# Scores of two groups issued together, transposes one step ahead, three gate and up tiles carried over

### Which function is being tuned?

```python
def block(qblk):                       # gqa_attention: 8 query heads, 2 kv heads, head_dim 64
    sc = jnp.einsum('bqkgd,bskd->bkgqs', qblk, k).astype(jnp.float32) * scale
    p = jax.nn.softmax(sc, axis=-1).astype(v.dtype)
    return jnp.einsum('bkgqs,bskd->bqkgd', p, v)

def swiglu(h, w_gate, w_up, w_down):
    return (jax.nn.silu(h @ w_gate) * (h @ w_up)) @ w_down

for l in range(DEPTH):                 # reference
    h = rmsnorm(x, g_pre_mix[l])
    m = hybrid_mixer(h, ...)           # Fourier, spatial gating, attention; then y @ w_out[l]
    x = x + rmsnorm(m, g_post_mix[l])
    h = rmsnorm(x, g_pre_ffn[l])
    f = swiglu(h, w_gate[l], w_up[l], w_down[l])
    x = x + rmsnorm(f, g_post_ffn[l])
```

### What was edited?

The planner issues the scores of two groups one behind the other, then the other work of both, then the values of two groups (in periods that have other work). A step of transposes is placed ahead of a down product, or of a gap, that stands before its reader. The last three of the 22 gate and up tiles of a block move to the start of the next period. On the SyncE queue the loads of the first two query blocks now stand ahead of four loads of gains.

```diff
--- before.py
+++ after.py
@@ -787,6 +787,7 @@
 LAG = 2
 NRING = 5
 T_MM = 0.24
+TAIL = 3
 PERIODS = NB + 2
 
 
@@ -795,9 +796,11 @@
     c, d = p - 1, p - 2
     steps = []
 
+    def ytr(i):
+        steps.append(("ytr", 4 * c + i, 0.6))
+
     def cproj(i):
         t = 4 * c + i
-        steps.append(("ytr", t, 0.6))
         for h in range(2):
             steps.extend([("cm", (t, h, k), 4 * T_MM) for k in (0, 4)])
 
@@ -808,26 +811,33 @@
     def htr(i):
         steps.append(("htr", 4 * c + i, 0.6))
 
+    def gate_up(b, f0, f1):
+        for f in range(f0, f1):
+            n = NFF * b + f
+            for kind in ("gate", "up"):
+                steps.extend([(kind, (n, k), 4 * T_MM) for k in (0, 4)])
+
     has_c, has_d = 0 <= c < NB, 0 <= d < NB
+    if has_d:
+        gate_up(d, NFF - TAIL, NFF)
     if has_c and has_d:
-        down(0), down(1), cproj(0), down(2), cproj(1), down(3), htr(0), cproj(2), down(4), htr(1)
-        cproj(3), down(5), htr(2), down(6), down(7), htr(3)
+        down(0), ytr(0), down(1), cproj(0), ytr(1), down(2), cproj(1), ytr(2), down(3), cproj(2), htr(0)
+        ytr(3), down(4), cproj(3), htr(1), down(5), htr(2), down(6), htr(3), down(7)
     elif has_c:
         steps.append(("gap", 0, 12.0))
-        cproj(0), cproj(1)
+        ytr(0), steps.append(("gap", 0, 1.5)), cproj(0)
+        ytr(1), steps.append(("gap", 0, 1.5)), cproj(1)
         for i in range(4):
             steps.append(("gap", 0, 8.0))
             htr(i)
             if i < 2:
-                cproj(i + 2)
+                ytr(i + 2), steps.append(("gap", 0, 1.5)), cproj(i + 2)
+        steps.append(("gap", 0, 1.5))
     elif has_d:
         for q in range(8):
             down(q)
     if has_c:
-        for f in range(NFF):
-            n = NFF * c + f
-            for kind in ("gate", "up"):
-                steps.extend([(kind, (n, k), 4 * T_MM) for k in (0, 4)])
+        gate_up(c, 0, NFF - TAIL)
     return steps
 
 
@@ -926,24 +936,27 @@
         others = other_steps(p)
         total = sum(s[2] for s in others)
         done, k = 0.0, 0
-        for s in range(128 if p < NB else 0):
-            i = 128 * p + s
-            v = i - LAG
+        batch = 2 if others else 1
+        for s in range(0, 128 if p < NB else 0, batch):
+            first = 128 * p + s
             begin = now
-            step("S", i, 0.25)
+            for i in range(first, first + batch):
+                step("S", i, 0.3)
+            v = first - LAG
             if NT < v and v % NT == 2:
                 due.append(v // NT - 1)
             finals()
-            goal = total * (s + 1) / 128 + (1.0 if v % NT == 0 else 0.0)
+            goal = total * (s + batch) / 128 + (1.0 if v % NT == 0 else 0.0)
             while k < len(others) and done + others[k][2] / 2 <= goal:
                 step(*others[k])
                 last[0] = others[k]
                 done += others[k][2]
                 k += 1
                 finals()
-            if v >= 0:
-                step("PV", v, 0.48)
-            now = max(now, begin + 0.95)
+            for v in range(first - LAG, first - LAG + batch):
+                if v >= 0:
+                    step("PV", v, 0.48)
+            now = max(now, begin + 0.95 * batch)
         for s in others[k:]:
             step(*s)
             last[0] = s
@@ -1098,11 +1111,12 @@
             e.dma_start(out=ring[u % NRING][:], in_=w).then_inc(g["w_ld"][u % NRING].sem, 16)
 
         def sp_E(e):
-            e.dma_start(out=gma[:], in_=pbcast(T["g_mix"][l, 512:1024])).then_inc(g["gain"][0].sem, 16)
-            e.dma_start(out=gpm[:], in_=pbcast(T["g_post_mix"][l])).then_inc(g["gain"][1].sem, 16)
-            e.dma_start(out=gpf[:], in_=pbcast(T["g_pre_ffn"][l])).then_inc(g["gain"][2].sem, 16)
-            e.dma_start(out=gpo[:], in_=pbcast(T["g_post_ffn"][l])).then_inc(g["gain"][3].sem, 16)
-            for kind, i in PLAN["SP"]:
+            for n_, (kind, i) in enumerate(PLAN["SP"]):
+                if n_ == 2:
+                    e.dma_start(out=gma[:], in_=pbcast(T["g_mix"][l, 512:1024])).then_inc(g["gain"][0].sem, 16)
+                    e.dma_start(out=gpm[:], in_=pbcast(T["g_post_mix"][l])).then_inc(g["gain"][1].sem, 16)
+                    e.dma_start(out=gpf[:], in_=pbcast(T["g_pre_ffn"][l])).then_inc(g["gain"][2].sem, 16)
+                    e.dma_start(out=gpo[:], in_=pbcast(T["g_post_ffn"][l])).then_inc(g["gain"][3].sem, 16)
                 if kind == "ldw":
                     sp_load_w(e, i)
                 elif kind == "ldq":
```

### What did one profiled run look like?

How to read it: one execution, slowest core, us unless ns; L and a number is a source line. 1 busy time by engine, 2 the same in 40 slices (tenths; PEclk the granted TensorE clock), 3 DMA queues, 4 the chain that set the end, 5 groups by cost and what they waited for, 6 DMA issues and landing times. The chain is left out here.

```text
span 5549.8 us, 76506 instructions; the slowest of 8 cores (5528.8 to 5549.8 us)
## 1 busy us (share of the span) xinstructions
PE 4681.4 (84%) x22472; PEld 1790.8 (32%) x22472; DVE 1771.0 (32%) x3029; ACT 3054.2 (55%) x4006; POOL 899.1 (16%) x1288
## 2 busy tenths in 40 slices
PE   4665399999999999999946644999999999999998
PEld 1321123333333333333423211233333333333333
DVE  4664202222222222223346642122222222222233
ACT  2433297666666666664133423976666666666641
POOL 2432201101010201011134422011010202010111
PEclk8775699999999999999967756999999999999999
DMA  5444322222222223222354353122222222232233
GB/s 111 98 98 110 74 49 98 79 100 96 85 95 88 99 77 103 75 101 88 116 118 100 92 116 79 38 101 80 99 96 85 91 94 95 74 106 75 101 100 104
DMA packets 172648, 511.02 MB, mean 92 GB/s; under 512 B 25120, under 2 KB 60064, under 8 KB 169120
## 3 DMA queue, kind: packets, MB, share of 16 engines
q1 hardware_dynamic: 160128, 452.65, 24.8%
q0 software_dynamic: 12128, 53.48, 6.3%
HBM read 454.68 MB, written 123.73 MB: 104 GB/s over the span
## 5 line engine op out<-in xcount | busy, mean ns | idle before, releaser
L1315 ACT ACTIVATE s_pt<-p_psS 128x1024 bf16<-128x1024 f32 x2048 | 2064.6, 1035 | 1176.4 <-PE p_psS L1181 1172.2
L1245 PE MATMUL p_psG<-s_h2T,s_ring 128*128 128x512 bf16 x5632 | 1399.5, 381 | 37.3 <-ACT s_h2T L1330 24.8
L1191 PE MATMUL p_psO<-s_pt,s_V 128*128 128x512 bf16 x4096 | 1228.4, 381 | 8.4 <-DVE s_oT L1355 8.4
L1181 PE MATMUL p_psS<-s_qT,s_kT 64*128 64x512 bf16 x4096 | 802.2, 387 | 74.8 <-DMA s_qT<-q_d 54.3
L354 PE MATMUL p_pz<-s_w_in,s_hT 128*128 128x512 bf16 x1536 | 484.7, 481 | 301.2 <-ACT s_hT L415 218.2
L1257 PE MATMUL p_psG<-s_w_d,s_aT 128*128 128x512 bf16 x2816 | 686.4, 380 | 7.4 <-DVE s_aT L1399 5.3
L1245 PEld LDWEIGHTS p_psG<-s_h2T,s_ring 128*128 128x128 bf16 x5632 | 464.8, 98 | 700.9 <-issue 286.7
L1392 DVE SCALAR_TENSOR_TENSOR s_th<-s_th,p_psG 128x512 f32<-128x512 f32 x352 | 241.7, 687 | 950.5 <-ACT s_th L1320 950.5
L1191 PEld LDWEIGHTS p_psO<-s_pt,s_V 128*128 128x128 bf16 x4096 | 370.6, 98 | 470.0 <-issue 97.5
L1181 PEld LDWEIGHTS p_psS<-s_qT,s_kT 64*128 64x128 bf16 x4096 | 203.6, 92 | 951.2 <-issue 951.2
L1399 DVE SCALAR_TENSOR_TENSOR s_aT<-s_th,p_psG 128x512 bf16<-128x512 f32 x352 | 241.9, 687 | 561.5 <-PE p_psG L1245 561.4
(11 more groups left out here) (110 smaller groups left out, 3363.5 us busy)
## 6 DMA issues: line engine op xcount, KB each, us to landing
s_ring<-wgu_d SPq DMA_DIRECT2D x352, 512.0 KB, 3.6
s_ring<-wo_d SPq DMA_DIRECT2D x64, 512.0 KB, 3.5
out<-s_xC SPq DMA_DIRECT2D x64, 512.0 KB, 2.6
s_xD<-out SPq DMA_DIRECT2D x64, 512.0 KB, 3.5
out<-s_xD SPq DMA_DIRECT2D x64, 512.0 KB, 2.6
wgu_d<-w_gu POOLq DMA_DIRECT2D x44, 512.0 KB, 5.7
s_xs<-x SPq DMA_DIRECT2D x32, 512.0 KB, 4.0
s_xC<-x SPq DMA_DIRECT2D x32, 512.0 KB, 3.6
```

The source lines that it names most:

```text
L1181: m = e.matmul(out=psS[i % 2][:, e_ * 512:(e_ + 1) * 512], lhsT=kT[64 * e_:64 * e_ + 64, kt * 128:(kt + 1) * 128], rhs=qT[b % 2][64 * e_:6 ...
L1191: m = e.matmul(out=psO[e_][:], lhsT=V[:, kt, e_:e_ + 2, :].rearrange("p a d -> p (a d)"), rhs=pt[i % 4][:, e_ * 512:(e_ + 1) * 512], start ...
L1245: m = e.matmul(out=bank(kind, n)[:], lhsT=w[:, a, kc, :], rhs=h2T[:, kc, :], start=(kc == 0), stop=(kc == 7))
L1315: e.activation(out=pt[i % 4][:], in_=psS[i % 2][:], func=AF.Exp, scale=0.125).then_inc(g["pt"].sem, 1)
```

### How long did it take before?

| what | value |
|---|---|
| timed runs, slowest core | 5993.2 us median of 3 (5569.8, 5993.2, 6199.95) |
| the profiled execution | 5551.34 us |
| its span on the slowest core | 5549.8 us (cores: 5528.8 to 5549.8) |
| mean granted TensorE clock | 0.921 of full speed |
| TensorE busy | 4681.4 us, 84% |
| ScalarE busy | 3054.2 us, 55% |
| VectorE busy | 1771.0 us, 32% |
| GpSimd busy | 899.1 us, 16% |
| stretch 1100 to 1300 us (phase E, layer 0) | TensorE busy 196.07 of 200 us, ScalarE 125.99, clock 1.00 |

### Faster or slower?

Run time went down by 4.5%.

The kernel after takes 0.9553 of the time of the kernel before (95% interval 0.9475 to 0.963): 4.5% faster. Its executions took 5332.42, 5338.28 and 5343.68 us; those of before, 5569.8 and 5606.22 us in the timed runs and 5551.34 us under the profiler. Both kernels also have executions in which some cores run at a lower granted clock and take some per cent longer (6199.95 and 5993.2 us before, 5544.44 us after); those are left out of every comparison here.

The account below looks back on a forecast made before the run. TensorE was taken to bound the kernel in the steady stretch of phase E. Turns 170, transposes 90 less 15, query loads 16 and carried tiles 5 sum to 266 us off 5551, near 5285 us, range 5200 to 5640.

Parts of the forecast that it names:

- the term of 170 us for turns: In phase E, dropping 448 visits a layer to the 64-row scores, 0.2 us each, saves 170 us in two layers.
- The term of 75 us for transposes issued ahead: Transposes ahead of their reader remove most waits for yT and h2T: 90 us in two layers, less 15 for shared-bank waits.
- The term of 16 us for early query loads: Query loads ahead of the gains shorten a wait of 26.9 us by some 8 us a layer, 16 in all.
- The carried tiles, 5 us: The same work done elsewhere gives perhaps 5 us where the scores have ended.
- The strongest way to the other side: Second scores of a pair wait for a late exp, 0.5 us in 896 pairs: 450 us, end 5735 us; slower 0.03.

### Why the prediction came out right, and where a term was off

The forecast was 5285 us against 5551 before, 266 us less, with 5200 to 5640 as the range. The measured spans are 5549.8 and 5342.1 us, 207.7 us less, a ratio of 0.963 (0.9553 by the timed runs). The direction was right and the chief mechanism holds; one term was too large and one too small, and these two misses partly cancel, which is luck.

**The main cause of the gain, and the term of 170 us for turns.** The change issues the scores of two groups one behind the other, so the array is turned from value matmuls on 128 rows to score matmuls on 64 rows and back half as often, 574 visits in place of 1022 in a layer, and each costs 0.20 us. It is shown by the kernel that keeps the rest of the change and its long stretches of other work, but visits the scores twice a batch: its TensorE is busy 247.1 us in a steady period, against 234.4 us with one visit, 12.7 us for 64 visits, where the forecast had 12.8 (0.20 to 0.22 us a visit, as the 234.4 us hold some 1.6 us lost to the low clock). The weight loads show the same. In the kernel before, the load for the scores starts at 1203.66 with the scores themselves (1203.67), while the load for the value matmuls starts at 1202.93, 0.21 us ahead of the first of them at 1203.14. The bracket of the second row says that the load stood idle for 0.42 us before it with no releaser in the profile:

```profile
1202.93 0.31 PEld L1191 LDWEIGHTS p_psO<-s_pt,s_V 128*128 128x128 bf16 x2
...
1203.66 0.10 PEld L1181 LDWEIGHTS p_psS<-s_qT,s_kT 64*128 64x128 bf16 x2 [0.42 <-issue]
```

The Trainium skill, page "TensorEngine Tiling (Array Packing)", section "Key Properties", says that changing the tiling mode, and not just the tile, drains TensorE. From the start of two values to the scores pass 0.53 us in the kernel before, and from there to the next work 0.32 us, where their columns alone take 0.43 and 0.21 us at the rate of the matmuls around them; this 0.1 us on each side of a visit, and its absence between two pairs of scores issued in a row (four values and four scores pass in 1.50 us, two visits of two and two in 1.70), agree with it.

**The term of 75 us for transposes issued ahead.** yT and h2T are the transposed operands that ScalarE copies out of the two PSUM banks which all work but the attention shares. The forecast took TensorE's waits for these copies away (98 us in two layers in the records, of which it counted 90) and allowed 15 us for new waits on the two shared banks. Together with the turns it made 18 us a period; measured were 13.7. The step that failed is this allowance. Without the pairing, the transposes ahead took 5.2 us off each of the six full periods of a layer and 2.5 us off period 1 (229.1 to 216.3 us, less the 10.3 us of work carried out of it), 67 us in two layers, so that the term was nearly right for them alone. With the pairing, two exps and a square stand on ScalarE ahead of the copy in place of one exp, and TensorE has no attention step left between the transposes and their reader. Two tiles of transposes that now stand next to each other hold both banks, TensorE waits 3.0 us (0.4 us with single groups), and the eight matmuls behind the wait ran at 1.2 GHz (granted clock 0.53 over 3.5 us) and lost about 1.6 us (four down matmuls took 1.66 us from start to start in place of 0.87, four value matmuls 1.76 in place of 0.96). That is 4.6 us in each of twelve periods, 55 us of the 66 by which the periods with scores fell short of the forecast (245 us less 179). With the two tiles moved apart the period went from 242.15 to 237.9 or 239.6 us and the span to 5295.4 us, 43 us less on the cores that had no low clock late in a layer.

**The parts don't add up one by one.** Against a period of 255.9 us, pairing alone took off 3.0 us, the transposes ahead (with the carried tiles and early loads) alone 5.2 us, both together 13.7 us. Pairing alone lengthens the yT wait from 2.3 to 3.9 us, with half clock behind it; the transposes ahead remove that wait, and only then most of the saving at the turns is kept (8.6 us a period, 250.7 to 242.15). The forecast priced each part against the kernel before.

**The term of 16 us for early query loads** was half of what came: the wait for the first queries fell from 26.95 to 9.51 us in layer 0 and from 27.4 to 10.9 us in layer 1, 34 us. The forecast gave no working for its 8 us a layer. In layer 0 the loads landed 5.5 us after their issue in place of 20.0, and were issued some 3 us earlier in the phase.

**The carried tiles, 5 us.** The last three gate and up tiles of a block now run in the next period; this was not run alone. From the issue of the last query load to the first load of the next layer, before took 720.5 us and after 701.9; less two attention periods at 13.7 and plus the 10.3 us of work carried in (48 matmuls at 0.215 us), some 1.5 us were gained in layer 0 by all that the change does there.

**A loss that was not foreseen.** In layer 1 of the kernel after, the same last stretch took 721.2 us, 19.3 us more than in layer 0 with the same waits. Two windows of it on the slowest core, core 7:

```profile
5105.00:5185.00 80.00, 69.16 (x357) 31.62 (x354) 33.98 (x44) 26.14 (x43) 27.92 (x31) 1.00 0.41 132
5185.00:5325.00 140.00, 138.25 (x532) 57.12 (x533) 40.49 (x56) 18.67 (x31) 10.00 (x11) 0.81 0.30 93
```

The granted clock was 0.81 for 140 us of nearly unbroken matmuls. Cores 6 and 7 had it in layer 1, cores 2 and 3 in layer 0 (0.81 over 120 us), the other four in neither, and the spans divide the same way: 5340.9 to 5342.1 us against 5320.9 to 5331.4. The metric is the slowest core, so this is a loss of 10 to 20 us in this execution. The profiled execution of before had none of it in its last stretches (0.97 to 1.00 on all cores); that the change brings it on is not shown.

**The sum as measured.** Two layers of seven periods: 2 x (6 x 13.7 + 7.5) = 179 us, where 7.5 is what period 1 saved (229.1 to 211.3 us) beside the 10.3 us of work carried out of it. Early loads: 34 us. Less 19 for the low clock at the end: 194 us of the 207.7; of the remaining 14 us some 8 lie ahead of the first attention period that has other work, mostly in phases that the change doesn't touch, and the rest are small differences in the periods and last stretches. Against the forecast: 66 us less in the periods, 19 us of low clock and 5 us of carried tiles, less 18 us more at the loads and these 14 us, make the 58 us by which it was off.

**The strongest way to the other side**, second scores of a pair held up by a late exp at 0.5 us a pair, didn't come: TensorE's waits in the steady period after list none for an exp. In the whole of phase E of layer 0 such waits went from 10.2 to 14.8 us, all near its start.

### What carries over to other kernels?

Where short matmuls on part of the rows alternate with matmuls on all of them, count the visits and read the price of one from the distances between starts; then put them together as far as the PSUM buffers allow (here two groups; more was not run). When work is bunched, another engine's queue gets bunched too: look again at every copy that TensorE waits for, and keep two tiles of transposes from filling both shared banks in a row. A wait of 2 to 4 us may cost more than its length, since the matmuls behind it can run at 1.2 GHz (1.6 us more behind the 3.0 us wait here).

### What did the runs show of the hardware that wasn't expected?

- The clock behind a wait isn't set by the wait's length alone. Behind 2.97 us it was 0.53 and behind 3.88 us 0.50, behind 1.64 us 1.00; behind 2.01 us it was 0.51 in one period and 1.00 in the next, worth 1.7 us. The Trainium skill, page "TensorE: Matmul & The Clock Gate", section "HAM oscillation — how this bites in real kernels", describes a kernel whose matmuls start at the low clock after every one of its waits. The rows behind 2.97 and 3.88 us agree with it, in kernels whose TensorE is busy 94 to 97% of a period; those behind 1.64 us and one of 2.01 us do not.
- A granted clock with a mean of 0.81, between the two levels, held for 140 us of nearly unbroken matmuls on two cores at a time. In the kernel that visits the scores twice it was cores 0 and 1 (0.81 in 5500 to 5540 us, 1.00 on the other six), and in the profiled execution of the kernel with the transposes moved apart none (at least 0.97 on all cores in 5150 to 5270 us). What sets it off is open.
